# Loading the first half panel of weights on a second queue, and the next panels ahead of the constants

**Profile.** One profiled execution on the slowest core, in us unless ns is written; L12 is line 12 of the kernel. 1 busy time (PEld: TensorE's weight loads), 2 busy tenths in 40 slices (PEclk: granted clock), 3 DMA queues, 4 the chain that ended last, 5 costly groups with the idle time before them and its releaser, 6 DMA issues.

```text
span 1640.6 us, 25252 instructions
## 1 busy us (share of the span) xinstructions
PE 1625.1 (99%) x9332; PEld 1366.6 (83%) x9332; DVE 1086.9 (66%) x1559; ACT 930.4 (57%) x1423; POOL 84.3 (5%) x118
## 2 busy tenths in 40 slices
PE   9999999999999999999999999999999999999998
PEld 6888888887778888888888888888888888678886
DVE  5977775455967745777554757775577754777754
ACT  6743664455866644565445536564466645866543
POOL 1441000001000000100000000000010000000000
PEclk9999999999999999999999999999999999999999
DMA  7422555572225555455567444455545555235552
GB/s 278 153 104 104 181 196 189 196 299 104 78 80 184 198 187 196 171 203 183 202 216 258 167 167 177 181 189 195 205 179 187 197 205 183 100 132 201 182 205 100
DMA packets 41344, 291.78 MB, mean 178 GB/s; under 512 B 4880, under 2 KB 5040, under 8 KB 6832
## 3 DMA queue, kind: packets, MB, share of 16 engines
q1 hardware_dynamic: 40000, 282.53, 47.5%
q0 software_dynamic: 1120, 7.88, 1.4%
q10 hardware_dynamic: 144, 0.26, 0.0%
HBM read 289.61 MB, written 1.05 MB: 177 GB/s over the span
## 4 chain that ended last, share of the span: by engine, by line
PE 94%; DVE 2%; ACT 2%; DMA 1%; issue 1%; SPq 0%; POOL 0%; POOLq 0%; ACTq 0%; DVEq 0%
PE ps L689 27%; PE ps L656 14%; PE ps L697 14%; PE ps L657 14%; PE ps L664 14%; PE ps L735 1%; PE ps L1128 1%; DMA raw<-in_stream 1%; PE ps L927 1%; PE ps L928 1%; PE ps L936 1%; DVE w_lo L2276 1%; PE ps L1430 1%; PE ps L1416 1%; PE ps L1012 0%
## 5 line engine op out<-in xcount | busy, mean ns | idle before, releaser
L2276 DVE TENSOR_TENSOR w_lo<-raw,w_hi 128x1024 fp32r<-128x1024 f32 x516 | 612.7, 1215 | 270.6 <-ACT w_hi L1602 270.2
L1602 ACT ACTIVATE w_hi<-raw 128x1024 fp32r<-128x1024 f32 x516 | 518.7, 1039 | 302.9 <-PE ps L664 288.1
L689 PE MATMUL ps<-h_both,w_hi 128*128 128x512 f32 x1920 | 462.2, 392 | 0.6 <-DVE tm L2360 0.3
L689 PEld LDWEIGHTS ps<-h_both,w_hi 128*128 128x128 f32 x1920 | 352.4, 188 | 70.0 <-issue 1.9
L656 PE MATMUL ps<-w_hi,hid_hi 128*128 128x512 f32 x660 | 257.8, 391 | 0.2 <-ACT w_hi L1602 0.2
L657 PE MATMUL ps<-w_hi,hid_lo 128*128 128x512 f32 x660 | 256.9, 389 | 0.0
L697 PEld LDWEIGHTS ps<-h_both,w_lo 128*128 128x128 f32 x1920 | 247.9, 191 | 10.4
L697 PE MATMUL ps<-h_both,w_lo 128*128 128x256 f32 x1920 | 251.3, 283 | 0.0
L2360 DVE TENSOR_TENSOR tm<-ps,tm 128x512 f32<-128x512 f32 x120 | 82.9, 691 | 152.1 <-ACT tm L1708 151.7
L664 PE MATMUL ps<-w_lo,hid_hi 128*128 128x512 f32 x660 | 177.6, 389 | 0.0
L1708 ACT ACTIVATE tm<-ps 128x512 f32<-128x512 f32 x120 | 71.7, 598 | 176.2 <-PE ps L697 176.2
(11 more groups left out here) (357 smaller groups left out, 1362.6 us busy)
## 6 DMA issues: line engine op xcount, KB each, us to landing
raw<-in_stream SPq DMA_DIRECT2D x265, 1024.0 KB, 4.8
ns_w<-in_ns_w POOLq DMA_DIRECT2D x1, 4096.0 KB, 16.6
ln_rows<-in_ln_rows POOLq DMA_DIRECT2D x2, 1024.0 KB, 9.7
const<-in_const SPq DMA_DIRECT2D x1, 1076.0 KB, 11.2
x_sb<-in_x SPq DMA_DIRECT2D x2, 512.0 KB, 5.6
raw<-in_stream SPq DMA_DIRECT2D x2, 512.0 KB, 7.4
out<-x_row SPq DMA_DIRECT2D x3, 256.0 KB, 2.3
row<-in_fin_rows SPq DMA_DIRECT2D x1, 512.0 KB, 18.0
```

The source lines that it names most:

```text
L689: pe.matmul(bank[c], w_hi[:, slot, cols], h_both[:, :, k, :], start=(k == 0), stop=False)
L1602: act.activation(w_hi[:, static % 2, part], raw[:, static % RING, part], ACT.Copy).then_inc(hi_ready, 1)
L2276: dve.tensor_tensor(w_lo[:, static % 2, part], raw[:, static % RING, part], w_hi[:, static % 2, part].bitcast(F32), ALU.subtract).then_inc ...
```

**Starting point.**

- time, median of 3 runs: 1642.8 us (1642.16 to 1643.41)
- span of the profiled execution: 1640.6 us
- PE busy: 1625.1 us (99%)
- DVE busy: 1086.9 us (66%)
- ACT busy: 930.4 us (57%)
- share of PE in the chain that ended last: 94%
- granted clock of PE, all 40 slices: 9 tenths or more
- bytes moved, mean rate: 291.78 MB, 178 GB/s

**Task.**

```python
def rms_norm(x, w):
    xf = x.astype(jnp.float32)
    y = xf * lax.rsqrt(jnp.mean(xf * xf, axis=-1, keepdims=True) + NORM_EPS)
    return (y * w.astype(jnp.float32)).astype(x.dtype)

def gdn_shortconv_mixer(h, w_in, qkv_conv, ...):
    qkv, z, a, b, b_gate, c_gate, hs = jnp.split(h @ w_in, ...)
    ...

def first_block(x, mix_norm, ...):
    for layer in range(DEPTH):
        h = rms_norm(x, mix_norm[layer])
        x = x + gdn_shortconv_mixer(h, ev_w_in[i], ...)     # layer 0
        ...
```

**Patch.** The first half of panel 0 is loaded on ACT's queue instead of third on SP's. Panels 2 and 3 are issued on SP's queue ahead of `norm_t` and the large part of `const`, instead of behind them. ACT rounds that first half panel ahead of its first `norm_store`, instead of behind it. ACT's wait for the constants moves from ahead of the squares of the input to behind them, and PE's from the end of the first block to behind panel 2. The second group of filler products on PE has five instead of nine.

```diff
@@ block.sync
             sp.dma_start(x_sb[:, :, 0:NB], dram["x"][:, :, 0:NB]).then_inc(params_loaded, 16)
             sp.dma_start(const[:, 0:CONST_FIRST], dram["const"][:, 0:CONST_FIRST]).then_inc(params_loaded, 16)
-            sp.dma_start(raw[:, 0, 0:PANEL // 2], dram["stream"][0, :, 0:PANEL // 2]).then_inc(raw_first, 16)
             sp.dma_start(x_sb[:, :, NB:], dram["x"][:, :, NB:]).then_inc(x2_loaded, 16)
             sp.dma_start(raw[:, 0, PANEL // 2:], dram["stream"][0, :, PANEL // 2:]).then_inc(raw_full[0], 16)
-            load(1, 1, None)
+            for q in range(1, min(RING, panels)):
+                load(q, q, None)
             sp.dma_start(norm_t[:, :, :], dram["norm_t"]).then_inc(const_loaded, 16)
             sp.dma_start(const[:, CONST_FIRST:], dram["const"][:, CONST_FIRST:]).then_inc(const_loaded, 16)
-            for q in range(2, min(RING, panels)):
-                load(q, q, None)
@@ block.tensor, enter
                 if at[layer][1] == 0:
-                    warm_up(9)
+                    warm_up(5)
...
                 multiply(q, 0, 0, 0, 1, h_hi, h_lo, fresh=layer)
-                if at[layer][1] == 0:
-                    pe.wait_ge(const_loaded, 32)
@@ block.tensor, delta_rule
                 enter("mix0", q)
                 multiply(q, 1, 1, 0, 0, h_hi, h_lo)
+                pe.wait_ge(const_loaded, 32)
                 block_t(0)
@@ block.scalar
         def _(act):
+            act.dma_start(raw[:, 0, 0:PANEL // 2], dram["stream"][0, :, 0:PANEL // 2]).then_inc(raw_first, 16)
             act.preload_act_table_set("silu_and_others")
@@ block.scalar, enter
                 if at[layer][1] == 0:
+                    split(q, 0, 0, 0, 0, (0,))
                     act.wait_ge(params_loaded, 32)
                     norm_store(layer, 0)
-                    split(q, 0, 0, 0, 0, (0,))
                     split(q, 0, 0, 0, 0, (1,))
...
-                if at[layer][1] == 0:
-                    act.wait_ge(const_loaded, 32)
                 after_kv = prod[following["kv"] + "_up"] if layer == "kv" and "kv" in following else None
                 if after_kv:
                     split(after_kv, 0, 0, 0, 0)
...
                 if after_kv:
                     split(after_kv, 0, 0, 0, 1)
+                if at[layer][1] == 0:
+                    act.wait_ge(const_loaded, 32)
                 if layer not in hidden_layers:
                     act.wait_ge(rstd_ready, at[layer][2] + 1)
```

**Estimate beforehand.** TensorE was taken to bound the kernel, carrying a shifted start to the end. The sum was 1.4 to 2.4 us later, say 1.5 us, on 1642.8 us; forecast 1644.2 us, between 1641.0 and 1646.0 us.

**Outcome.** The edit hardly moved the run time (+0.17%).

The changed kernel took 1644.94 us (median of 21 runs, 1644.22 to 1646.92), the kernel before 1642.19 us beside it (21 runs, 1641.74 to 1643.41). The ratio is 1.0017, with a 95% interval of 1.0011 to 1.0023: 2.75 us slower.

What follows compares the result with a forecast made beforehand.

Steps and rivals of the forecast that it cites:

- the mechanism: At panel 2: ScalarE and VectorE still wait for the constants, now last, so rounding starts at 23.2 to 24.2 us, not 21.81.
- The landing of the constants: Behind panel 2 on the DMA engines: one panel, 1.05 MB at 413 GB/s, another 2.5 us, so 24.2 us.
- the time given back by the second queue: At the landing of the constants: earlier issue on a second queue may give back 0.5 to 1 us.
- The step on panel 0: Ahead of panel 0: early rounding helps, but the extra load makes the transposes begin later; a few tenths gain at most.
- what panel 0 gains is waited away: At panel 2: TensorE follows the later rounding, so any gain at panel 0, a few tenths at most, is lost waiting.
- The bound on the gain: TensorE's waits ahead of panels 0 and 2, 1.19 and 0.95 us, are about all to win: 2.1 us, 1640.7 us.

**Why the prediction was right, and where it was not.**

The prediction was no change within 0.2%, on the slow side, at 1644.2 us (its sum, 1642.8 us and 1.5 us later, makes 1644.3 us); the measured time was 1644.94 us against 1642.19 us. So the direction, the range and the mechanism held, but the shift was 2.75 us and not 1.5 us. That the time came within 0.8 us of the forecast is in part luck: the 1642.8 us that it started from, the median of 3 runs, is 0.6 us above the time of the kernel before that was measured beside the change.

**The main cause is the wait for the constants ahead of panel 2.** The change loads panels 2 and 3 ahead of the large constants, but ScalarE and VectorE still wait for all constants before they touch panel 2. So the panel landed at about 16 us and was rounded at 24.34 us, when the constants were there; before the change it was rounded at 21.81 us, when it had itself just landed. TensorE's start on panel 2 went from 23.01 to 25.45 us, 2.44 us, it is busy throughout from 30 to 40 us, and behind that its longer stops are those of the kernel before but for one of 0.74 us, so the shift stays: the time rose by 2.75 us. With the change whole and only this wait moved behind panels 2 and 3, TensorE started panel 2 at 23.70 us and the kernel took 1643.31 us, 0.9 us above the kernel before beside it (ratio 1.0008, 0.9999 to 1.0017) instead of 2.75 us.

**The landing of the constants was right, the time given back by the second queue did not come.** The prediction put the landing of the constants where the last panel used to land: the landing of panel 2 before, about 21.7 us, plus one panel's bytes, 1.05 MB, at the 413 GB/s of that stretch, 24.2 us. They landed at 24.32 us. It then took off 0.5 to 1 us for the earlier issue on a second queue, and its 1.5 us counts on most of that; but the rounding started at 24.34 us, just behind the late end of the forecast 23.2 to 24.2 us. No run shows that the second queue gives any time back here. These are the loads of the constants in the four kernels that issue them behind the panels, the changed kernel, the one with only the wait moved in it, then the two with the half panel on SP's queue, with the wait ahead of panel 2 and behind panel 3 (count, size, us to landing):

```profile
const<-in_const SPq DMA_DIRECT2D x1, 1076.0 KB, 18.2
const<-in_const SPq DMA_DIRECT2D x1, 1076.0 KB, 18.8
const<-in_const SPq DMA_DIRECT2D x1, 1076.0 KB, 18.2
const<-in_const SPq DMA_DIRECT2D x1, 1076.0 KB, 17.6
```

They were issued at 6.10, 6.12, 6.94 and 6.51 us, so they landed at 24.3 and 24.9 us with the second queue and at 25.2 and 24.1 us without it. The last two have the same loads in the same order and differ by 1 us, more than the queue can be made out against.

**The step on panel 0 failed in its sign.** The prediction counted on a gain of a few tenths at panel 0, because one rounding is taken out of its way while the input comes a little later. In its place TensorE started panel 0 at 11.17 us instead of 9.81 us, 1.36 us later. The rounding did go out of the way; it was done from 5.11 us on, and that brought panel 0 some 1.4 us nearer to the transposes (from 4.40 us behind their start to 3.04 us). But the transposes began 2.72 us later, at 8.13 us instead of 5.41 us: the small part of the constants, the second of the two loads that the transposes wait for, took 6.6 us from issue to landing instead of 3.8 us. These are the DMA issues from 0.6 to 2.04 us, first of the kernel before, then of the changed kernel (count, size, us to landing):

```profile
x_sb<-in_x SPq DMA_DIRECT2D x1, 512.0 KB, 3.8
const<-in_const SPq DMA_DIRECT2D x1, 76.0 KB, 3.8
```

```profile
raw<-in_stream ACTq DMA_DIRECT2D x1, 512.0 KB, 4.4
x_sb<-in_x SPq DMA_DIRECT2D x1, 512.0 KB, 5.9
const<-in_const SPq DMA_DIRECT2D x1, 76.0 KB, 6.6
```

On SP's queue the half panel stood behind the input; on a queue of its own it started with the input, 512 KB beside 588 KB, and both came through later than the input had before, the half panel at 5.1 us and the input at 6.6 us instead of 4.5 us. The Trainium skill says of this, in "DMA: Bandwidth & Descriptors", Issuing engines are not separate DMA queues, that loads issued by different engines run on the same 16 DMA engines and interleave. The trace agrees: with the half panel back on SP's queue, and the panels still ahead of the constants, the input load took 3.7 us again and the small constants 4.0 us. In all three kernels with the half panel on ScalarE's queue the input took 5.9 to 6.0 us, in all three with it on SP's queue 3.7 to 3.8 us. The loads behind the input on SP's queue are also issued some 0.4 us earlier in the changed kernel; no run separates that from the second queue.

**This error was hidden by the wait for the constants.** TensorE was through with the first block at 23.96 us (25.45 us less the 1.49 us of its stop) instead of 22.06 us. Of these 1.90 us, 1.36 us are the late start of panel 0, and 0.5 us are the clock, which was still 0.50 there: the first two products of panel 0 started 0.66 and 0.41 us apart from the next instead of 0.34 and 0.23 us. TensorE would have waited for panel 2 in either case. So "what panel 0 gains is waited away" held, with a loss in place of the gain. With the rest of the change kept and the constants back ahead of panels 2 and 3, the loss is seen by itself: panel 2 started at 24.23 us and the kernel took 1643.74 us, 1.3 us above the kernel before (ratio 1.0009, 1.0000 to 1.0018).

**The parts do not add up, for the most part because of the clock.** The second queue with the early rounding costs 1.3 us, the order of the loads without them 5.4 us (1647.86 us), both together 2.75 us. In the kernel with the order alone the input is in time: TensorE is through with the first block at 22.37 us and stands still for 3.91 us until panel 2; its granted clock drops from 1.00 to 0.50, from 2.4 to 1.2 GHz, and the first half of panel 2 takes 5.29 us instead of 2.90 us, 2.4 us more. In the whole change the late input has shortened that stop to 1.49 us, and the clock stays at 1.00. The rest is in the sum itself: the 1.2 us by which the late input alone delays panel 2 are spent under the wait for the constants when both are there, and the constants landed 0.8 us later in the profile of the order alone, which is within the spread above. One flaw of the change covers part of the other.

**The bound on the gain held in the one kernel that tests it.** The prediction said that the two early stops of TensorE, 1.19 and 0.95 us, are about all there is to win, down to 1640.7 us. With the panels ahead of the constants, the wait for the constants behind panel 3, and the half panel on SP's queue, the kernel took 1641.17 us, 1.3 us below the kernel before (ratio 0.9993, 0.9984 to 1.0002, so no gain is not excluded).

What is not settled is the last 0.3 us of the 2.75 us. The profiled execution of the changed kernel has one stop of 0.74 us near 133 us that no other engine explains (0.2 us at that line in two of the other kernels); whether it recurs in other executions is not known. No run took the early rounding or the five instead of nine filler products by itself, so what each is worth is not shown apart from the second queue.

**What to carry to other kernels.**

When loads are put in another order, go through every wait on the load that moves back: the engine stands at the wait, not at the use, and here 1 MB of constants that panel 2 does not read held its rounding up by some 2 us beyond everything else that it waits for. Move the wait to the first use before, or together with, the load; the same order cost 5.4 us with the wait ahead of the panel, and with it behind the kernel was 6.7 us faster, 1.3 us below the kernel before, which its interval does not set apart from no gain. A load that everything waits for at the start is better not made to share its first microseconds with a second queue: here the half panel, queued behind the input, left the input's landing at 3.8 us after issue, and on a queue of its own it moved it to 5.9 us.

**What was not expected of the hardware.**

- A half panel of 512 KB on ScalarE's queue, issued in the same moment as the input on SP's, moved the landing of the input from 3.8 to 5.9 us after issue and that of the 76 KB behind it from 3.8 to 6.6 us.
- A stop of TensorE costs more than its length where the clock falls with it. Ahead of panel 2 a stop of 1.49 us left the granted clock at 1.00; after one of 3.91 us the clock was 0.50 for about 6 us, which cost 2.4 us on top. At the start the changed kernel's stop of 2.67 us ahead of the transposes was followed by a clock of 0.50 from 9 to 12 us, with five filler products, whose results nothing uses, running in that stretch; before, without that stop, it was 1.00 there.
- Panel 2 landed some 6 us earlier by being issued 2.4 us earlier and ahead of 1.1 MB of constants (about 16 us instead of 21.7 us); none of it reached TensorE.
